# Seven landing buffers, a new order of the splits, transposes for the row scales, and a tail in three parts, in a decoder layer on eight cores

**Trace summary.** How to read it: one execution, slowest core, us unless ns; L and a number is a source line. 1 busy time by engine, 2 the same in 40 slices (tenths; PEclk the granted TensorE clock), 3 DMA queues, 4 the chain that set the end, 5 groups by cost and what they waited for, 6 DMA issues and landing times.

```text
span 289.9 us, 4478 instructions; the slowest of 8 cores (285.0 to 289.9 us)
## 1 busy us (share of the span) xinstructions
PE 274.1 (95%) x1681; PEld 244.0 (84%) x1681; DVE 226.0 (78%) x308; ACT 197.0 (68%) x286; POOL 79.9 (28%) x129
## 2 busy tenths in 40 slices
PE   8999989999999999999998899999899979999991
PEld 8999979999999999998997877678688857787771
DVE  1789992868969897988766988996767669788764
ACT  2879942953325858749579597997768568786833
POOL 0000002034489888763037480004600000000000
PEclk9999999999999999999999999999999999999998
DMA  6999244044045201112479481779899999999801
GB/s 129 298 309 314 98 145 147 0 145 147 2 113 192 75 28 47 16 58 75 145 267 296 163 328 47 278 248 310 303 311 313 321 356 337 334 349 339 317 7 72
DMA packets 12021, 56.36 MB, mean 194 GB/s; under 512 B 1480, under 2 KB 2632, under 8 KB 7392
## 3 DMA queue, kind: packets, MB, share of 16 engines
q1 hardware_dynamic: 12000, 56.08, 58.3%
HBM read 55.55 MB, written 0.52 MB: 193 GB/s over the span
## 4 chain that ended last, share of the span: by engine, by line
PE 38%; DMA 26%; DVE 16%; ACT 9%; issue 6%; POOL 3%; SPq 1%; ACTq 0%; DVEq 0%; POOLq 0%
DMA raw_r<-in_w 10%; PE ps L1411 9%; PE ps L1412 9%; PE ps L1413 9%; DMA raw_x<-in_w 7%; DVE slot L1257 6%; DMA raw<-in_w_v 6%; ACT slot L879 4%; PE ps L1510 3%; POOL slot L549 3%; DMA direct<-in_w 3%; DVE x_raw L1001 2%; DVE x L1015 2%; PE ps L1627 1%; DVE w_lo L976 1%
## 5 line engine op out<-in xcount | busy, mean ns | idle before, releaser
L1257 DVE TENSOR_TENSOR slot<-raw_r,slot 128x2048 fp32r<-128x2048 f32 (+1 forms) x19 | 41.3, 2181 | 12.7 <-ACT slot L879 12.7
L879 ACT ACTIVATE slot<-raw_r 128x2048 fp32r<-128x2048 f32 (+1 forms) x20 | 36.6, 1834 | 14.4 <-DMA raw_r<-in_w 14.4
L1411 PE MATMUL ps<-wv_hi,x 128*116 128x256 f32 (+1 forms) x144 | 41.7, 290 | 0.3 <-DVE x L1015 0.2
L1413 PE MATMUL ps<-wv_hi,x 128*116 128x256 f32 (+1 forms) x144 | 40.6, 282 | 0.0
L1412 PE MATMUL ps<-wv_lo,x 128*116 128x256 f32 (+1 forms) x144 | 40.6, 282 | 0.0
L1257 DVE TENSOR_TENSOR slot<-raw_x,slot 128x2048 fp32r<-128x2048 f32 (+1 forms) x15 | 32.2, 2151 | 6.2 <-ACT slot L879 6.1
L1411 PE MATMUL ps<-x,w_hi 128*128 128x348 f32 x96 | 31.7, 330 | 0.1
L879 ACT ACTIVATE slot<-raw_x 128x2048 fp32r<-128x2048 f32 (+1 forms) x15 | 26.9, 1799 | 6.3 <-DMA raw_x<-in_w 5.8
L1412 PE MATMUL ps<-x,w_hi 128*128 128x348 f32 x96 | 30.9, 322 | 0.0
L1413 PE MATMUL ps<-x,w_lo 128*128 128x348 f32 x96 | 30.7, 320 | 0.0
L1411 PE MATMUL ps<-slot,at_hi 128*128 128x512 f32 x64 | 26.1, 408 | 2.0 <-POOL slot L549 1.4
(11 more groups left out here) (216 smaller groups left out, 673.5 us busy)
## 6 DMA issues: line engine op xcount, KB each, us to landing
raw_r<-in_w SPq DMA_DIRECT2D x19, 1024.0 KB, 10.4
raw_x<-in_w SPq DMA_DIRECT2D x14, 1024.0 KB, 10.9
raw<-in_w SPq DMA_DIRECT2D x19, 512.0 KB, 3.5
direct<-in_w SPq DMA_DIRECT2D x3, 1024.0 KB, 7.7
x_raw<-in_xt SPq DMA_DIRECT2D x8, 290.0 KB, 10.4
x_raw<-in_xt SPq DMA_DIRECT2D x8, 232.0 KB, 7.5
raw<-in_w_v SPq DMA_DIRECT2D x4, 260.0 KB, 7.1
raw<-in_w_v SPq DMA_DIRECT2D x2, 520.0 KB, 9.0
```

The lines of the kernel that those rows point to most:

```text
L879: nc.scalar.activation(slot2[m % SLOT2][:, 0, c], source2(m)[:, c], ACT.Copy).then_inc(hi2_done, 1)
L1257: nc.vector.tensor_tensor(t[:, 1, c], source2(m)[:, c], t[:, 0, c].bitcast(F32), ALU.subtract).then_inc(lo2_done, 1)
L1411: nc.tensor.matmul(dst, stat[0], mov[0], start=first, stop=False)
L1413: return nc.tensor.matmul(dst, stat[1], mov[0], start=False, stop=last)
```

**Old kernel.**

| what | before |
| --- | --- |
| median time (lowest to highest of 3 runs) | 294.11 us (293.11 to 296.31) |
| the profiled execution: its time, its span (core 2) | 291.62 us, 289.9 us |
| spans of the eight cores | 285.0 to 289.9 us |
| TensorE busy, share of the span | 274.1 us, 95% |
| VectorE, ScalarE, GpSimd busy | 226.0, 197.0, 79.9 us |
| TensorE busy in 60 to 150 us, core 2 | 89.59 of 90 us |
| in 150 to 170 us | 17.72 of 20 us |
| in 170 to 183 us | 11.94 of 13 us |
| in 183 to 200 us | 16.69 of 17 us |
| in 200 to 215 us | 13.55 of 15 us (core 7: 9.57) |
| in 215 to 240 us | 23.31 of 25 us |
| in 240 to 277 us | 36.83 of 37 us |
| TensorE waits for the low part of piece 11 by GpSimd, core 2 / core 7 | 1.4 / 5.4 us |
| TensorE waits for VectorE's k_ev (L1180), whose high part ScalarE makes behind slot 0 | 1.3 us |
| last add (L1387) and last square (L962), 128x512 each | 0.69 and 0.63 us |

**Reference program.**

```python
hn = _rmsnorm(h, mix_norm_g[l])
proj = hn @ w_in[l]
...
h = h + jnp.concatenate([attn, conf, sc], axis=-1) @ w_out[l]
hn = _rmsnorm(h, mlp_norm_g[l])
h = h + jnp.square(jax.nn.relu(hn @ w_mlp1[l])) @ w_mlp2[l]
...
out = _rmsnorm(h, final_norm_g)
return out[:, N_META:]
```

**Change tried.** Two more landing buffers are added for the second weight stream (RAW2 is 7), and piece 8 is loaded behind the scores of the last head, pieces from 9 on behind the short convolution. GpSimd makes the low part of piece 8, in eight instructions of 256 columns, in place of piece 11, and that of piece 0 in two parts. The calls of ScalarE and VectorE stand in a new order around pieces 0 and 2, stream entries 1, 15, 17 and 18, and the mixers' outputs. The row scales are spread by three transposes of a broadcast column for each bank, so the diagonal matrices are gone. The last products, adds and squares come in three parts (a half and two quarters) in place of two halves, and the final gain and scale of the second half are one instruction.

```diff
@@ -82,15 +82,16 @@
-RAW2, SLOT2 = 5, 6
+RAW2, SLOT2 = 7, 6
 WO_K = [4, 5, 0, 1, 2, 6, 7, 3]
...
 POOL_RING = (6, 7, 14, 16)
-POOL_LO = (0, 11)
+POOL_LO = (0, 8)
 POOL_CUT = D // 4
+TAIL = [(0, 0, HALF), (1, 0, HALF // 2), (1, HALF // 2, HALF)]
@@ -263,15 +263,17 @@
         at_lo = sb("at_lo", [P, 2, HALF], F32R)
-        y = sb("y", [P, D], F32)
+        assert at[0] <= R_Q + 4 * HALF * 8
+        raw2_l = sb("raw2_l", [P, 2, 2 * D], F32)
         assert at[0] <= R_R
...
         assert 2 * D <= (RAW - 1) * 2 * VF and (WV + N_E) % RAW == RAW - 1
-        raw2_r = sb("raw2_r", [P, RAW2 - 2, 2 * D], F32, R_R)
-        raw2 = [raw2_x[:, i, :] for i in range(2)] + [raw2_r[:, i, :] for i in range(RAW2 - 2)]
+        raw2_r = sb("raw2_r", [P, 3, 2 * D], F32, R_R)
+        y = sb("y", [P, D], F32)
+        raw2 = [raw2_x[:, i, :] for i in range(2)] + [raw2_r[:, i, :] for i in range(3)] + [raw2_l[:, i, :] for i in range(2)]
@@ -413,7 +415,7 @@
-            return [slice(D * f, D * (f + 1)) for f in range(2)] if m in (2, 4, N_E2 - 1) else [slice(0, 2 * D)]
+            return [slice(D * f, D * (f + 1)) for f in range(2)] if m in (0, 2, 4, N_E2 - 1) else [slice(0, 2 * D)]
@@ -510,10 +512,13 @@
             load_2(7)
+            sp.wait_ge(s_done, HEADS)
+            load_2(8)
...
             sp.dma_start(h[:, :], x_own).then_inc(s_h, 16)
-            for m in range(8, N_E2):
+            sp.wait_ge(sc_ready, 2)
+            for m in range(9, N_E2):
                 load_2(m)
@@ -542,14 +547,15 @@
-                pool.wait_ge(hi2_done, hi2_count(m, 0))
                 t = slot2[m % SLOT2]
-                for c0 in range(0, 2 * D, POOL_CUT):
-                    c = slice(c0, c0 + POOL_CUT)
-                    ins = nc.gpsimd.tensor_tensor(t[:, 1, c], source2(m)[:, c], t[:, 0, c].bitcast(F32), ALU.subtract)
-                ins.then_inc(lo2_pool, 1)
-                split[0] += 1
-                pool.wait_ge(lo2_pool, split[0])
+                for i, part in enumerate(split_parts(m)):
+                    pool.wait_ge(hi2_done, hi2_count(m, i))
+                    for c0 in range(part.start, part.stop, POOL_CUT):
+                        c = slice(c0, c0 + POOL_CUT)
+                        ins = nc.gpsimd.tensor_tensor(t[:, 1, c], source2(m)[:, c], t[:, 0, c].bitcast(F32), ALU.subtract)
+                    ins.then_inc(lo2_pool, 1)
+                    split[0] += 1
+                    pool.wait_ge(lo2_pool, split[0])
@@ -844,8 +850,8 @@
             nc.scalar.activation(ln_rstd[:, :], ln_log[:, :], ACT.Exp, scale=-0.5).then_inc(ln_act, 1)
+            key_again(4)
             stream(15)
-            key_again(4)
             normalized(0)
@@ -887,26 +893,28 @@
                                      bias=prm[:, B_PW + o:B_PW + o + 1]).then_inc(conf_hi, 1)
-            split_hi2(0)
             key_hi(3, (1,))
             key_again(6)
+            stream(17)
             weights_hi(5)
-            stream(17)
             normalized(1)
             key_hi(3, (2,))
+            mixed_hi(1)
+            split_hi2(0, slice(0, 1))
             key_again(7)
             stream(18)
-            mixed_hi(1)
+            split_hi2(0, slice(1, 2))
             exp(6)
...
             nc.scalar.preload_act_table_set("sqrt_and_others")
-            split_hi2(2)
+            split_hi2(2, slice(0, 1))
+            normalized(2)
             weights_hi(7)
-            normalized(2)
             short_hi(1)
             mixed_hi(2)
+            split_hi2(2, slice(1, 2))
             split_hi2(3)
@@ -957,13 +965,13 @@
-            for i in range(2):
-                act.wait_ge(h2_done, i + 1)
-                nc.scalar.activation(squares[:, HALF * i:HALF * (i + 1)], h[:, HALF * i:HALF * (i + 1)], ACT.Square,
-                                     accum_out=h_ss[:, 1 + i:2 + i]).then_inc(y_ss, 1)
-            act.wait_ge(y_ss, 2)
-            act.wait_ge(y_mean, 1)
-            nc.scalar.activation(h_std[:, 1:2], h_ss[:, 2:3], ACT.Sqrt, scale=1.0 / D, bias=h_ss[:, 3:4]).then_inc(y_std, 1)
+            for n, (i, c0, c1) in enumerate(TAIL):
+                c = slice(HALF * i + c0, HALF * i + c1)
+                act.wait_ge(h2_done, n + 1)
+                nc.scalar.activation(squares[:, c], h[:, c], ACT.Square, accum_out=h_ss[:, 1 + n:2 + n]).then_inc(y_ss, 1)
+            act.wait_ge(y_ss, 3)
+            act.wait_ge(y_mean, 2)
+            nc.scalar.activation(h_std[:, 1:2], h_ss[:, 3:4], ACT.Sqrt, scale=1.0 / D, bias=h_ss[:, 5:6]).then_inc(y_std, 1)
             act.wait_ge(y_rstd, 1)
@@ -1024,6 +1032,7 @@
                     stream(0)
+                    stream(1)
                 if n > KT:
@@ -1035,7 +1044,6 @@
-            stream(1)
             add_squares(5, 1)
@@ -1047,10 +1055,6 @@
-            dve.wait_ge(s_const, 16)
-            nc.vector.tensor_tensor(diag[0:TW, :, :], ident[0:TW, 0:TW].unsqueeze(1).broadcast_to([TW, NT, TW]),
-                                    rstd[0:TW, 0:2 * NT].rearrange("p (t two) -> p t two", two=2)[:, :, 0:1].broadcast_to([TW, NT, TW]),
-                                    ALU.mult).then_inc(diag_done, 1)
             value_lo(0)
@@ -1312,14 +1317,14 @@
             out_sum(4)
+            stream(17)
             weights_lo(5)
-            stream(17)
             short_evac(1, 0)
             key_lo(3, (2,))
+            mixed_lo(1)
             out_sum(5)
+            row_max(6)
             stream(18)
-            mixed_lo(1)
-            row_max(6)
             row_max(7)
@@ -1381,27 +1386,26 @@
             dve.wait_ge(s_g, 16)
-            def add(i):
-                c = slice(HALF * i, HALF * (i + 1))
-                dve.wait_ge(last_done, i + 1)
-                nc.vector.tensor_tensor(h[:, c], ps[:, 6 + i, :], h[:, c], ALU.add).then_inc(h2_done, 1)
-
-            def gain(i):
-                c = slice(HALF * i, HALF * (i + 1))
-                dve.wait_ge(h2_done, i + 1)
-                nc.vector.tensor_tensor(y[:, c], h[:, c], g_row[:, c], ALU.mult).then_inc(yg_done, 1)
-
-            add(0)
-            gain(0)
-            add(1)
+            def add(n, c, src):
+                dve.wait_ge(last_done, n + 1)
+                if n == 2:
+                    dve.wait_ge(h2_done, 2)
+                nc.vector.tensor_tensor(h[:, c], src, h[:, c], ALU.add).then_inc(h2_done, 1)
+
+            add(0, slice(0, HALF), ps[:, 6, :])
+            add(1, slice(HALF, D), ps[:, 7, :])
+            add(2, slice(D - HALF // 2, D), ps[:, 2, 0:HALF // 2])
             dve.wait_ge(y_ss, 1)
-            nc.vector.tensor_scalar(h_ss[:, 3:4], h_ss[:, 1:2], 1.0 / D, EPS, ALU.mult, ALU.add).then_inc(y_mean, 1)
-            gain(1)
+            nc.vector.tensor_scalar(h_ss[:, 4:5], h_ss[:, 1:2], 1.0 / D, EPS, ALU.mult, ALU.add).then_inc(y_mean, 1)
+            dve.wait_ge(y_ss, 2)
+            dve.wait_ge(y_mean, 1)
+            nc.vector.scalar_tensor_tensor(h_ss[:, 5:6], h_ss[:, 2:3], 1.0 / D, h_ss[:, 4:5], ALU.mult, ALU.add).then_inc(y_mean, 1)
+            nc.vector.tensor_tensor(y[:, 0:HALF], h[:, 0:HALF], g_row[:, 0:HALF], ALU.mult).then_inc(yg_done, 1)
             dve.wait_ge(y_std, 1)
...
             dve.wait_ge(y_rstd, 1)
-            dve.wait_ge(yg_done, 2)
-            nc.vector.tensor_scalar(y[:, HALF:D], y[:, HALF:D], h_rstd[:, 1:2], None, ALU.mult).then_inc(y_out[1], 1)
+            dve.wait_ge(h2_done, 3)
+            nc.vector.scalar_tensor_tensor(y[:, HALF:D], h[:, HALF:D], h_rstd[:, 1:2], g_row[:, HALF:D], ALU.mult, ALU.mult).then_inc(y_out[1], 1)
@@ -1499,9 +1503,12 @@
                 b = unit(f"bc{i}")
-                pe.wait_ge(diag_done, 1)
-                nc.tensor.matmul(ps[:, b, 0:CH], ones[0:TW, :], diag[0:TW, 3 * i:3 * i + 3, :].rearrange("p t c -> p (t c)"), start=True,
-                                 stop=True).then_inc(fill_done, 1)
+                pe.wait_ge(rstd_done, 1)
+                pe.wait_ge(s_const, 16)
+                for t in range(3 * i, 3 * i + 3):
+                    c = slice(TW * (t - 3 * i), TW * (t - 3 * i + 1))
+                    ins = nc.tensor.transpose(ps[:, b, c], rstd[0:TW, 2 * t:2 * t + 1].broadcast_to([TW, P]), ident[0:TW, 0:TW])
+                ins.then_inc(fill_done, 1)
@@ -1766,21 +1773,22 @@
-                def product(j, f, i):
+                def product(j, f, i, c0=0, c1=HALF):
                     w = slot2[(FIRST_E2["m2", q] + j) % SLOT2]
                     a = slice(P * (2 * j + f), P * (2 * j + f + 1))
-                    c = slice(D * f + HALF * i, D * f + HALF * (i + 1))
-                    return three(ps[:, 6 + i, :], (at_hi[:, q % 2, a], at_lo[:, q % 2, a]), (w[:, 0, c], w[:, 1, c]),
-                                 q + j + f == 0, q == NQ - 1 and j + f == 2)
+                    c = slice(D * f + HALF * i + c0, D * f + HALF * i + c1)
+                    return three(ps[:, 2, 0:c1 - c0] if c0 else ps[:, 6 + i, c0:c1], (at_hi[:, q % 2, a], at_lo[:, q % 2, a]), (w[:, 0, c], w[:, 1, c]),
```

(14 more changed lines are left out.)

**Outcome.** The edit cost 4.1% of the run time.

| | before | after |
| --- | --- | --- |
| median | 293.61 us (292.6 to 296.31, 4 runs) | 304.37 us (304.15 to 304.54, 4 runs) |
| ratio, 95% interval | | 1.041 (1.035 to 1.047) |
| profiled execution: time, span (slowest core) | 291.62, 289.9 us (core 2) | 304.24, 302.5 us (core 2) |
| TensorE busy | 274.1 us, 95% | 278.0 us, 92% |
| TensorE's wait for GpSimd's MLP piece | 1.3 to 5.4 us (piece 11) | 11.2 to 11.8 us (piece 8) |

The kernel became 4% slower.

A forecast was written before the change was run, and what follows sets the result against it. TensorE, busy 95% of the span, was taken to bound the kernel. For core 2, 8.0 us of pause and clock, plus 0.8 for the convolution, less 5.8 given back, made +3.0 us: 297.0 us, range 291.5 to 301.

The forecast's parts named there:

- The place and the sign: At MLP piece 8, GpSimd's low part comes after TensorE asks at 197.0 us; kernel slower by over 1%, chance 0.47.
- an earlier load would not help: ScalarE has no gap before 190.54 us, so a piece loaded sooner does not start this sooner.
- The pause: TensorE stands still 6 us for piece 8: GpSimd starts at 192.4, ends at 200 to 205, taken as 203.
- The clock: Behind the pause, a lower granted clock adds 2 us; core 7 lost 2.4 us after 5.4 us of waiting.
- What is given back: Savings of 5.8 us on core 2: piece 11's GpSimd wait (1.4), late weights, k_ev, row-scale spreads, last add and square.
- The late weights: Between 215 and 240 us, two more buffers let loads run ahead and save 1.7 us of waiting.
- The spread of the row scales: Three transposes take about 0.33 us in place of a 348-column matmul's 0.62; 0.9 us saved over three spreads.
- From the last add to the last scaling: At the kernel's end, the halved last add and square give back 0.5 us.
- the 1.3 us wait for k_ev: TensorE's wait for k_ev: 1.3 us given back, as ScalarE no longer puts slot 0 before it.
- The delay of GpSimd's short convolution: Moving slot 0 later delays GpSimd's short convolution by some 5 us and takes back about 0.8 us.
- The way to the other side: If GpSimd meets few splits and takes 7.7 us: pause about 3 us, clock holds, kernel ends near 291.5 us.
- the two terms of the pause: At piece 8: 6 us of TensorE standing still and 2 us for the lower clock, 8.0 us together.

**Why the direction was right and the size wrong.**

The main cause: GpSimd makes the low part of MLP piece 8 in eight instructions while VectorE makes the low parts of pieces 9 to 13, and each of these subtractions of VectorE (its splits) holds one GpSimd instruction up. The work took 16.3 us instead of 5 to 8, TensorE stood still for 11.2 to 11.8 us on all cores, and the granted clock was lower behind it. With the low parts of pieces 8 and 11 both made by VectorE, and all else of the change kept, the kernel took 286.5 us instead of 304.4. With piece 8 left on GpSimd but in one instruction it took 287.8 us.

The prediction was 297.0 us, range 291.5 to 301; measured were 304.37. The step that failed is how long GpSimd would need for piece 8 beside VectorE's splits, and with it TensorE's pause; the price of the clock behind the pause was too small as well. Point by point:

- **The place and the sign were right.** It said that GpSimd would hand over piece 8 after TensorE asks for it, and that an earlier load would not help since ScalarE is not free sooner. ScalarE's high parts of 8 and 9 ran at 189.33 us without a gap before them, GpSimd began at 191.37.
- **The pause was put at 6 us and was 11.2 to 11.8: the term that was mis-sized.** The prediction took about 10.5 us for GpSimd, below the 12.2 that core 7 had shown before. GpSimd's times are a ladder with a step of 2.1 us: about 8, 10 and 12.2 us before, by core; 14.3 with piece 8 on GpSimd in the old kernel; 16.3 after. One step is one VectorE split that holds an instruction up: 2.77 us instead of about 0.7. The question that it did not ask was how many splits VectorE would have ready. Freed of piece 8 and with loads that had come early, VectorE made five in that time (one at 193.06, two from 196.11, two from 202.10 us), and then had none, because the slot of piece 8 itself was not free. Five long ones and three short make 5 x 2.77 + 1.2 + 2 x 0.74, about 16.5 us, against 16.33 measured. With piece 8 moved in the kernel before and nothing else changed it was already four splits and a pause of 9.7 us, so moving the piece, and not the new buffers or orders, makes most of the pause.
- **The clock was put at 2 us and cost 6.6.** The prediction took the price from core 7 before, which had the half clock (1.2 GHz) for a few microseconds behind its pause. That part came, and at about that price: on core 2 the clock was 0.50 from 208 to 212 us, 10 instructions where some 19 go through at 1.00, which is 2 us. Not foreseen was 0.81 later on, in three stretches of about 15 us between 220 and 289 us on core 2: 33 instructions in 8 us instead of 38, which is an estimated 5 to 6 us over the three. With the pause filled by 44 spare matmuls the clock stayed at 1.00 (2.4 GHz) and the kernel took 297.8 us.
- **What is given back was put at 5.8 us less 0.8, and came to 5.0 in all**: 286.5 us without GpSimd's pieces against 291.55 beside it, ratio 0.982 (0.978 to 0.986). The parts differ. The late weights are gone (TensorE busy 25.00 of 25 us from 215 to 240 us, 23.31 before; in the kernel of 286.5 us also 25.00, at clock 1.00). The spread of the row scales takes 0.46 us instead of 0.62, 0.16 saved where 0.3 was claimed. From the last add to the last scaling 297.01 to 298.54 us, 1.5 us instead of 2.0, as claimed. But the 1.3 us wait for k_ev gave way to one of 2.0 us for the low part of the last stream entry, which now stands behind more work of ScalarE:

```profile
PE ps L1415 <- POOL slot L555: 11.2, 1, 11.2
PE ps L1517 <- DVE w_lo L984: 2.0, 1, 2.0
PE ps L1715 <- DVE h L1350: 1.1, 1, 1.1
```

  These are TensorE's longest waits from 140 us on, core 2 after. The delay of GpSimd's short convolution, put at 0.8 us, did not come; on core 2 it ended at 168.1 us, 5 us earlier than before (173.3), and TensorE did not wait for it.
- **The way to the other side was a real one, but not for eight instructions.** The prediction said: if GpSimd meets few splits and takes 7.7 us, the pause is 3 us, the clock holds, 291.5 us. In two instructions GpSimd took 7.2 us, TensorE waited 2.7 and the kernel took 289.5 us.

So the sum of what is given back was right within its interval, in part by luck, since several of its parts missed and offset each other, and the two terms of the pause were too small by about 5 us each. The kernels were timed beside medians of 293.6, 291.6 and 292.1 us for the kernel before, so differences between them are good to about 2 us.

Why VectorE and GpSimd hold each other up: the Trainium skill, page "SBUF — State Buffer", section "Who interferes with whom", says that a VectorE instruction with two SBUF inputs contends with a GpSimd instruction that reads SBUF, and that whichever issues first has the shared port for its whole instruction. The traces agree in both directions: 2.77 us for a 256-column GpSimd instruction behind a split, and 5.54 us for a split (2.28 alone) behind one GpSimd instruction of 2,048 columns.

**What to carry to other kernels.**

When work goes to an engine that another one can hold up for a whole instruction, count the instructions of the other that will fall into it, and cut the work into few pieces: the same subtraction took 5.1 us in one, 7.2 in two and 16.3 in eight. The other engine pays for a long piece: one of its own subtractions took 5.54 us instead of 2.28. Ask too what the relieved engine does with its time; here it used it to hold GpSimd up. A pause of TensorE that all cores share can cost more than its length: 44 useless matmuls in an 11 us pause made this kernel 6.6 us faster.

**What the runs showed of the hardware.**

A third clock level, 0.81, appeared behind a pause of TensorE that all eight cores had. In the changed kernel (pause of 11.2 to 11.8 us) every core showed it: cores 0 to 3 in three stretches of about 15 us behind the pause, cores 4 to 7 in two of 4 to 7 us. With GpSimd at piece 11 in the changed kernel (pause of 5.4 us on all cores) it lay on two to six of eight cores in each of six runs (mean clock 0.92 to 0.94); in the traced one, cores 6 and 7 took 297.7 and 297.8 us where the others took 287.6 to 291.9. With piece 8 on GpSimd in the kernel before (7.6 to 9.7 us) two to six cores had it in each of four runs (mean clock 0.91 to 0.93). In all these ten runs the cores concerned were whole pairs of neighbours: 0 and 1, 2 and 3, 4 and 5, or 6 and 7. With a pause of 2.7 us, of 0.6 us or none, and with the pause filled, it did not come in the traces; nor did it in the kernel before, whose pause was 5.4 us on core 7 and 1.3 to 3.3 us on the others.

In the changed kernel cores 0 to 3 had 0.81 once more, early: core 2 was granted it from 192 us on, and its matmuls were 0.26 us apart instead of 0.23 before its own pause began at 196.6; so a core's clock does not follow its own work alone. The Trainium skill, page "TensorE: Matmul & The Clock Gate", section "Seeing it yourself", names a state at 13/16 of the clock, set by a peak-current limit for the whole die. The level agrees with 0.81. That it takes a whole die agrees with single executions of three kernels, in which all four cores of one die had a mean clock of 0.81 to 0.84, but not with the traces behind a pause: with the pause of 5.4 us, cores 6 and 7 had a mean of 0.93 and core 4 on the same die 0.98. What sets 0.81 off stays open. A common restart of all cores after the pause would fit most of the rows, but not core 2's 0.81 ahead of its own pause, and it was not tested by itself.
